# State-space layer: matrix loads begun by GpSimd in place of ScalarE

**Profile.** The page is one execution under the profiler, slowest core; times in us unless marked ns, Lnnn a source line. Parts: engine busy times, 40 slices in busy tenths (PEclk is TensorE's granted clock), DMA queues, the critical chain, the costliest instruction groups (busy, mean ns, idle before and its releaser), DMA issues.

```text
span 2881.1 us, 46128 instructions
## 1 busy us (share of the span) xinstructions
PE 2841.2 (99%) x19454; PEld 2585.9 (90%) x19454; DVE 1848.5 (64%) x2543; ACT 1408.0 (49%) x1980; POOL 374.1 (13%) x420
## 2 busy tenths in 40 slices
PE   8999999999999999999999999989999999999998
PEld 8999988998899998999998899878889899988997
DVE  6998655776576665677665666677555555555555
ACT  5434645556555555444444445654545444444444
POOL 0000000000000000007883654122000000000000
PEclk9999999999999999999999999999999999999999
DMA  7555455552555555567776666586655555555553
GB/s 243 191 190 174 137 201 182 190 188 88 175 188 171 171 174 176 191 203 241 237 239 214 237 234 210 200 248 194 199 191 190 194 197 194 190 190 196 197 192 132
DMA packets 288047, 557.99 MB, mean 194 GB/s; under 512 B 25376, under 2 KB 35872, under 8 KB 287584
## 3 DMA queue, kind: packets, MB, share of 16 engines
q1 hardware_dynamic: 275328, 514.49, 54.3%
q0 software_dynamic: 5600, 22.78, 2.0%
q10 hardware_dynamic: 6912, 17.76, 1.8%
HBM read 530.87 MB, written 24.12 MB: 193 GB/s over the span
## 4 chain that ended last, share of the span: by engine, by line
PE 91%; DVE 4%; ACT 2%; DMA 1%; issue 1%; SPq 0%; ACTq 0%; POOL 0%; DVEq 0%
PE G L506 86%; PE T L506 3%; DVE WL L1714 1%; ACT WH L1103 1%; DVE Y L1722 1%; DMA FD<-s_k 1%; PE T L585 1%; DMA s_k<-VAR 1%; DVE XX L1714 0%; PE G L983 0%; ACT L1100 0%; ACT SC_e L1106 0%; DVE ZZ L2374 0%; DVE ST L1795 0%; DVE SC_e L1722 0%
## 5 line engine op out<-in xcount | busy, mean ns | idle before, releaser
L1714 DVE TENSOR_TENSOR WL<-RAW,WH 128x1024 fp32r<-128x1024 f32 (+1 forms) x948 | 1183.1, 1256 | 766.3 <-ACT WH L1103 756.6
L1103 ACT ACTIVATE WH<-RAW 128x1024 fp32r<-128x1024 f32 (+1 forms) x948 | 994.7, 1056 | 1027.7 <-PE G L506 1026.5
L506 PE MATMUL G<-A1h,WH 128*128 128x256 f32 (+1 forms) x2587 | 720.4, 280 | 3.1 <-DVE WL L1714 2.1
L506 PE MATMUL G<-A1l,WH 128*128 128x256 f32 x2560 | 712.9, 278 | 0.0
L506 PE MATMUL G<-A1h,WL 128*128 128x256 f32 x2560 | 711.5, 278 | 0.0
L506 PEld LDWEIGHTS G<-A1h,WH 128*128 128x128 f32 x2587 | 487.3, 189 | 7.0 <-DVE WL L1714 3.1
L506 PEld LDWEIGHTS G<-A1l,WH 128*128 128x128 f32 x2560 | 483.9, 189 | 0.4
L506 PEld LDWEIGHTS G<-A1h,WL 128*128 128x128 f32 x2560 | 482.9, 189 | 0.0
L506 PE MATMUL G<-WH,Bh 128*128 128x512 f32 x1024 | 399.3, 390 | 0.6 <-DVE WL L1714 0.6
L506 PE MATMUL G<-WH,Bl 128*128 128x512 f32 x1024 | 398.5, 389 | 0.0
L506 PE MATMUL G<-WL,Bh 128*128 128x512 f32 x1024 | 398.5, 389 | 0.0
(11 more groups left out here) (332 smaller groups left out, 3461.5 us busy)
## 6 DMA issues: line engine op xcount, KB each, us to landing
RAW<-in_mlp_w SPq DMA_DIRECT2D x256, 1024.0 KB, 5.3
RAW<-in_even_w_in SPq DMA_DIRECT2D x52, 1024.0 KB, 5.1
RAW<-in_a_w_in SPq DMA_DIRECT2D x48, 1024.0 KB, 5.2
RAW<-in_b_w_glu SPq DMA_DIRECT2D x32, 1024.0 KB, 5.2
RAW<-in_odd_w_in SPq DMA_DIRECT2D x20, 1024.0 KB, 5.1
RAW<-in_even_w_out SPq DMA_DIRECT2D x16, 1024.0 KB, 5.0
RAW<-in_odd_w_out SPq DMA_DIRECT2D x16, 1024.0 KB, 5.0
RAW<-in_a_w_out SPq DMA_DIRECT2D x16, 1024.0 KB, 5.0
```

What stands on the lines that cost most here:

```text
L506: return e.matmul(out, lhsT, rhs, start=start, stop=stop, skip_group_check=True)
L1103: return e.activation(out, in_, ACT.Copy, scale=scale, bias=0.0)
L1714: return e.tensor_tensor(out, a, b, op)
```

**Old kernel.**

| quantity | value |
|---|---|
| time, median of 3 runs | 2878.56 us (2876.49 to 2884.39) |
| span of the profiled execution | 2881.1 us |
| PE (TensorE) busy | 2841.2 us, 99% |
| DVE (VectorE) busy | 1848.5 us, 64% |
| ACT (ScalarE) busy | 1408.0 us, 49% |
| POOL (GpSimd) busy | 374.1 us, 13% |
| mean granted TensorE clock | 0.995 |

**Reference program.**

```python
def s5_mixer(h, a_re, a_im, log_dt, b_re, b_im, c_re, c_im, d_skip, w_glu):
    ...
    u = h.astype(F32).reshape(B, S, S5_GROUPS, S5_GROUP)

    def per_sequence(u_s):
        bu_re = jnp.einsum('sgc,gpc->sgp', u_s, bb_re)
        bu_im = jnp.einsum('sgc,gpc->sgp', u_s, bb_im)
        _, _, x_re, x_im = lax.associative_scan(
            _scan_combine, (a_seq_re, a_seq_im, bu_re, bu_im), axis=0)
        return jnp.einsum('sgp,gcp->sgc', x_re, cr) - jnp.einsum('sgp,gcp->sgc', x_im, ci)

    y = lax.map(per_sequence, u).reshape(B, S, D)
    y = y + d_skip.astype(F32) * h.astype(F32)
    g = jax.nn.gelu(y).astype(h.dtype)
    val, gate = jnp.split(g @ w_glu, 2, axis=-1)
    return val * jax.nn.sigmoid(gate)
```

**Patch.** Fourteen drive loads and twelve readout loads, drive from the third and readout from the fifth on, are issued by GpSimd. In iteration `a` it issues them behind the sums of tile `a`; the drive matrices of tiles 2 and 3 behind the scaling of tile 0's inputs. They no longer wait for the stores of the matrices, which GpSimd has itself waited for earlier, but for the TensorE work that last read the buffer. Completion is counted on semaphores of their own, apart from those of SyncE's loads.

```diff
--- before.py
+++ after.py
@@ -407,8 +407,8 @@
     c_t, c_c = sig("c_t"), sig("c_c")
     t_arg = sig("t_arg")
     t_tab = sig("t_tab")
-    w_back = [sig(f"w_back{i}") for i in range(2)]
-    r_back = [sig(f"r_back{i}") for i in range(4)]
+    w_back = [sig(f"w_back{i}") for i in range(4)]
+    r_back = [sig(f"r_back{i}") for i in range(8)]
     h_out = [sig(f"h_out{i}") for i in range(4)]
     stack = [sig(f"stack{i}") for i in range(4)]
     y_t = sig("y_t")
@@ -439,6 +439,12 @@
 
     def in_time(v):
         return v.rearrange("p (k j) -> p j k", j=4)
+
+    def back_w(a):
+        return a % 2 + (0 if a >= 2 else 2)
+
+    def back_r(a):
+        return a % 4 + (0 if a >= 4 else 4)
 
     def block_bank(a):
         return G[a] if a < 2 else TB[2 + a % 2]
@@ -972,7 +978,7 @@
 
 
         def turn_w(a):
-            e.wait_ge(*w_back[a % 2][a])
+            e.wait_ge(*w_back[back_w(a)][a])
             if a:
                 e.wait_ge(*wt_c[a - 1])
             else:
@@ -985,8 +991,8 @@
 
         def within(a):
             T, W, R = block_bank(a), WB[a % 2], RD[a % 4]
-            e.wait_ge(*w_back[a % 2][a])
-            e.wait_ge(*r_back[a % 4][a])
+            e.wait_ge(*w_back[back_w(a)][a])
+            e.wait_ge(*r_back[back_r(a)][a])
             if a < 2:
                 e.wait_ge(*taken(on_pair[0], a))
             else:
@@ -1586,14 +1592,6 @@
             e.wait_ge(*f_c[a])
             e.dma_start(KR[a], KD[a % 2]).then_inc(*k_out[a % 2].up(a, 16))
 
-        def drive_matrices(a):
-            e.wait_ge(*sp_w[a])
-            e.dma_start(WB[a % 2][:, :, :, :], SPW[a]).then_inc(*w_back[a % 2].up(a, 16))
-
-        def readout_matrices(a):
-            e.wait_ge(*sp_r[a])
-            e.dma_start(RD[a % 4][:, :, :, :], SPR[a]).then_inc(*r_back[a % 4].up(a, 16))
-
         def decay(a):
             if a >= 2:
                 e.wait_ge(*scan[a - 2])
@@ -1617,7 +1615,6 @@
             turned(0)
             within(0)
             blocks_out(0)
-            drive_matrices(2)
 
         beside(params())
         mlp(0, "s", HT, lambda k: col("norm_mix", 16 + k), first_matrices)
@@ -1627,20 +1624,15 @@
         turned(1)
         within(1)
         blocks_out(1)
-        drive_matrices(3)
         for a in range(16):
             if a < 15:
                 decay(a + 1)
             if a >= 2:
                 gelu_of(a - 2)
-                if a < 14:
-                    readout_matrices(a + 2)
             if 1 <= a < 15:
                 turned(a + 1)
                 within(a + 1)
                 blocks_out(a + 1)
-                if a < 13:
-                    drive_matrices(a + 3)
             if a == 12:
                 limit[0] = first_half("gl0") + 2
                 for _ in range(2):
@@ -2571,6 +2563,15 @@
         for i in range(2):
             e.memset(FD[i][:, :, :], 0.0).then_inc(*zeros.up("fd"))
 
+        def drive_matrices(a):
+            e.wait_ge(*wt_t[a - 2])
+            e.wait_ge(*f_mm[a - 2])
+            e.dma_start(WB[a % 2][:, :, :, :], SPW[a]).then_inc(*w_back[back_w(a)].up(a, 16))
+
+        def readout_matrices(a):
+            e.wait_ge(*y_mm[a - 4])
+            e.dma_start(RD[a % 4][:, :, :, :], SPR[a]).then_inc(*r_back[back_r(a)].up(a, 16))
+
         def inputs(a):
             m = slice(4 * a, 4 * a + 4)
             e.wait_ge(*stack[a // 4][3])
@@ -2580,6 +2581,8 @@
             e.memset(ZX[i][:, :, :, 0:1], 0.0)
         e.wait_ge(*d_step["rbs"])
         inputs(0)
+        drive_matrices(2)
+        drive_matrices(3)
         for a in range(16):
             if a < 15:
                 inputs(a + 1)
@@ -2590,6 +2593,10 @@
             z = XX[a % 2][:, :, :, :].rearrange("p i h (a b) -> p i h a b", b=64)[:, :, :, :, 0:63]
             tt(x[:, 0], z[:, 0, 0], z[:, 1, 1], ALU.subtract)
             tt(x[:, 1], z[:, 0, 1], z[:, 1, 0], ALU.add).then_inc(*x_sum.up(a))
+            if 2 <= a < 14:
+                readout_matrices(a + 2)
+            if 1 <= a < 13:
+                drive_matrices(a + 3)
 
 
     def sp(e):
```

**Outcome.** Slower: a run takes 0.89% more time than it did.

| quantity | before | after |
|---|---|---|
| time, median | 2877.52 us (2874.26 to 2884.39, 4 runs) | 2901.6 us (2900.22 to 2902.27, 4 runs) |
| span of the profiled execution | 2881.1 us | 2898.4 us |
| PE busy | 2841.2 us | 2839.7 us |
| POOL busy | 374.1 us | 395.6 us |

The changed kernel takes 1.0089 times the time of before (95% interval 1.0074 to 1.0105), 24.1 us more by the medians. That is outside the predicted range, and on the slower side.

A forecast was written before the change was run, and what follows sets the result against it. TensorE, busy 99% of the span, was taken as the bound, with block round-trip waits stretching the state-space stage. A 5 to 9 us gain roughly cancelled the later drive loads' loss: 2878.5 us, range 2867 to 2890.

The forecast's parts named there:

- gain and loss in balance: State-space stage: 5 to 9 us gained from shorter block stores roughly cancels the loss from later drive loads; within 0.3%, chance 0.57.
- The drive loads: State-space stage: GpSimd issues drive loads 4 us later, a lag of about 2 us once, then roughly 6.3 us a tile.
- The gain from an emptier ScalarE queue: Block stores on ScalarE's queue shorten by 2 to 3 us, most of 9.2 us read-back waits go; gain 5 to 9 us.
- The pace before: State-space stage before the change: 6.2 us a tile with waits, first drive products at 1887.87, last at 1980.76, 15 tiles on.
- The strongest way to the other side: Drive loads land 2 us late in all 13 tiles, TensorE also slowed: 13 times about 1.3 us, 2895 us; slower, chance 0.21.

**Why the prediction was wrong.**

**The cause of the outcome.** The change puts the readout load of tile a+2 behind GpSimd's sums of tile a. TensorE reads that matrix in its iteration a+1, in the block product (which makes a tile's small block from its drive and readout matrices), and it gets there at nearly the same moment as GpSimd gets through the sums: for tile 4 the load was begun at 1902.91 us, the product could have started at 1903.1 us, and it waited until the load had landed, 4.8 us after its issue. This came six times, 27.3 us in all, once for each second tile. With only the readout loads given to GpSimd the kernel took 2901.41 us, as with the whole change (2901.6 us); with only the drive loads given to it, 2874.82 us; with both given to it but the readout load placed ahead of the wait for VectorE's work on the tile (its rotation and scan, which the sums need), 2876.44 us, against 2876.64 us before. So the place of this one load is the cause, and neither the issuing engine nor its queue is.

**The step that failed.** The prediction forecast no change, with gain and loss in balance, and followed the drive load only: when it would be begun, how long it takes, when TensorE needs it. For the readout load, which moved by the same edit and behind the same sums, it counted nothing but its issue ahead of the drive load. The trace of before already held what was needed (timeline before; `L1595` is ScalarE's issue of a readout load, POOL's `VAR<-XX` the sums):

```profile
1926.57 0.33 ACTq L1595 DMA_DIRECT2D RD<-s_r  x1
...
1933.28 1.40 POOL L2471 TENSOR_TENSOR VAR<-XX 128x252 f32<-128x252 f32 x2 [4.67 <-DVE XX L1714]
...
1934.77 0.64 PE L506 MATMUL T<-RD,WB 128*32 128x128 f32 x16
```

ScalarE began a readout load at 1926.57 us, it took 6.3 us to land, and the block product that reads it started at 1934.77 us, 8.2 us after the issue and so with 1.9 us to spare. The sums behind which the change puts that issue ended at 1934.7 us (1933.28 plus 1.40), at the very start of the product; a tile later they ended at 1940.2 us and the product started at 1940.29. So at full pace the load would be begun just when it is needed, and the wait is its whole duration. These rows could have been read beforehand.

**The drive loads.** They were predicted to be about 2 us late, which would run the loop at 6.3 us a tile. The mechanism exists: with the drive loads alone moved TensorE waited for them four times, 6.3 us in all, at most 2.7 us, and the stage ran at 95.9 / 15 = 6.4 us a tile. It is smaller than 13 waits of about 1 us: only some loads came late, with landings from 3.8 to 7.0 us.

**The gain from an emptier ScalarE queue.** This step had its mechanism wrong too. The prediction expected the stores of the blocks to shorten by 2 to 3 us once the large loads had left their queue, and TensorE's waits for a block that SyncE reads back from HBM, 9.2 us, to go with that. The stores did not shorten: their median from issue to landing was 3.9 us before, 4.2 us with the whole change, 4.6 us with the drive loads alone moved and 5.3 us with the readout load placed ahead. The waits for the read-back shrank all the same, to 1.4 us with the drive loads alone moved, while 6.3 us of waiting for drive loads came up, and the time was 0.9998 times that of before (0.9986 to 1.001). So for this half of the change gain and loss did cancel, as forecast, but not for the reason that was forecast, and the half that was left out decided the outcome. Added up, TensorE's waits for loads and read-backs were 9.9 us before, 7.7 us with the drive loads alone moved, 11.5 us with the readout load ahead and 10.0 us with both loads ahead (each from one profiled execution): they changed place more than they went away. Why those for the read-back shrank, these runs do not show.

**The pace before.** The prediction took 1980.76 us for the last drive product and counted 15 tiles to it. The last starts at 1986.20 us, so the stage ran at 98.3 / 15 = 6.6 us a tile and not 6.2 us. This made the comparison with 6.3 us look closer than it was, but it is not what missed the outcome.

**The strongest way to the other side.** It named slower, by drive loads late in all 13 tiles, 2895 us. That the time came out slower, at 2901.6 us, is no confirmation of it: the drive loads alone cost nothing measurable, and it was another load that did it.

**The clock as an extra cost.** In the 3 us of work behind each of the six waits TensorE had a granted clock of 0.50 to 0.57, at or near the 1.2 GHz level. Behind the first one it was 0.50 from 1908 to 1911 us and 1.00 again from 1914 us, after TensorE had worked through. There it cost about 1.9 us beside the 4.7 us waited. Over all six it was 9.7 us: from the third drive product to the last the stage took 37.0 us more than at the full pace of 5.52 us a tile, and 27.3 us of that were waits. By the Trainium skill, "TensorE: Matmul & The Clock Gate", section "Part 1: The HAM clock gate", the engine is throttled by default and activity releases the throttle. The trace agrees, with 1.00 ahead of the wait and 0.50 behind it.

**The sum.** Between the first and the last drive product the stage grew from 98.3 to 121.2 us. 22.9 us there stand beside 24.1 us between the medians. Six waits give +27.3 us, the vanished waits of before -9.2 us for the read-back and -0.8 us for others. Up to the third drive product the stage took 12.4 us against 9.9 us, of which 1.5 us was a wait for a drive load, so +2.6 us. Slower work behind waits was there before as well, 6.7 us (granted clock 0.60 from 1916 to 1923 us), against 9.7 us after, so +3.0 us. Together that is 22.9 us.

**What to carry to other kernels.**

When DMA issues move to another engine, list for each buffer by itself the first instruction that reads it and in which iteration, and compare the new issue time plus a measured landing with it: an issue cost of 0.6 us is nothing beside a load that has lost its lead. Put a prefetch at the first point where its buffer is free, ahead of any wait that belongs to the engine's other work; here the same load, on the same engine, cost 25 us behind such a wait (2901.6 against 2876.44 us) and nothing measurable ahead of it. Allow for a long landing: the twelve readout loads begun ahead of that wait took between 5.1 and 8.3 us, and some were still late. A wait that the profile calls "issue" in front of an instruction with several operands is best read by asking which operand no earlier instruction of that tile has yet read.

**What the runs showed of the hardware.**

Loads begun by GpSimd landed about as soon as those begun by ScalarE: 5.6 us against 5.8 us for 512 KB, and 4.7 us against 6.5 us for 640 KB, the latter on less busy DMA engines (share 0.62 against 0.71 from 1870 to 2010 us). With the readout load placed ahead the DMA engines were as busy as before (0.73), and the medians were 4.7 us for 512 KB and 6.1 us for 640 KB; with both loads ahead, at the same share, 6.1 us and 5.6 us. GpSimd's issue took 0.53 to 0.59 us and ScalarE's 0.33 to 0.45 us, by the medians. By the Trainium skill, "DMA: Bandwidth & Descriptors", section "Issuing engines are not separate DMA queues", transfers of all issuing engines run on the same 16 DMA engines and interleave, and issuing from several engines saves only the issue time. The traces are in line with that: with the DMA engines about equally busy, 640 KB took 6.1 us begun by GpSimd and 6.5 us begun by ScalarE, and the stores left alone on ScalarE's queue took 4.2 us, against 3.9 us beside the loads.

A pipeline with one late load did not slow down evenly. It ran one tile at full pace, 5.5 us, and the next at about 12 us, since the engines off the path worked on during the wait and handed the next load its lead back.
